# A two-tile transformer kernel: routing in four parts, more sums on TensorE, longer turns, moved landing places

**Trace summary.** How to read it: one execution, slowest core, us unless ns; L and a number is a source line. 1 busy time by engine, 2 the same in 40 slices (tenths; PEclk the granted TensorE clock), 3 DMA queues, 4 the chain that set the end, 5 groups by cost and what they waited for, 6 DMA issues and landing times.

```text
span 2904.8 us, 21247 instructions
## 1 busy us (share of the span) xinstructions
PE 2368.7 (82%) x7967; PEld 1401.1 (48%) x7967; DVE 1773.0 (61%) x1916; ACT 825.0 (28%) x1122; POOL 734.5 (25%) x522
## 2 busy tenths in 40 slices
PE   8989999989888898689999989778948503777776
PEld 6877778777764335234444445564413201222222
DVE  6868788886777737423323336795474897444444
ACT  5767677766562103010000011221110001000100
POOL 0000000000001116111111112574124686445543
PEclk9999999999999999999999999769979857999999
DMA  7969999987288999999999999999979999999998
GB/s 281 364 245 370 367 362 372 365 296 266 103 303 323 403 379 387 421 422 421 421 422 421 422 385 407 402 376 390 412 250 368 422 422 422 422 422 422 421 421 344
DMA packets 158913, 1077.81 MB, mean 371 GB/s; under 512 B 17355, under 2 KB 25707, under 8 KB 30812
## 3 DMA queue, kind: packets, MB, share of 16 engines
q1 hardware_dynamic: 84876, 539.30, 47.5%
q0 software_dynamic: 73936, 537.17, 45.5%
HBM read 1074.25 MB, written 2.15 MB: 371 GB/s over the span
## 4 chain that ended last, share of the span: by engine, by line
DMA 44%; PE 33%; DVE 10%; POOL 4%; ACT 4%; issue 4%; SPq 0%; DVEq 0%; ACTq 0%; POOLq 0%
DMA ring<-in_weights_dram 16%; PE ps L615 14%; DMA row<-in_peer_v_dram,expert 9%; PE ps L601 6%; DMA ring<-in_peer_v_dram,expert 6%; PE ps L1047 5%; DMA kv_mem<-in_weights_dram 5%; DMA row<-in_peer_u_dram,expert 4%; DVE w_lo L1463 4%; POOL row L2104 3%; DVE resid L1618 3%; PE ps L606 3%; DMA work<-in_weights_dram 3%; ACT w_hi L1063 3%; POOL ring L2104 1%
## 5 line engine op out<-in xcount | busy, mean ns | idle before, releaser
L1592 DVE CUSTOM_DVE_ANT_0 row<-row,xn 128x2048 f32<-128x2048 f32 x218 | 498.2, 2290 | 634.4 <-PE ps L615 402.7
L2104 POOL DMA_INDIRECT row<-in_peer_u_dram,expert x218 | 283.7, 1301 | 1570.6 <-PE ps L615 876.1
L1463 DVE TENSOR_TENSOR w_lo<-ring,w_hi 128x2048 fp32r<-128x2048 f32 (+2 forms) x196 | 435.6, 2227 | 119.7 <-ACT w_hi L1063 89.1
L615 PE MATMUL ps<-ring,act 128*128 128x512 f32 (+2 forms) x1040 | 461.1, 594 | 43.0 <-DMA ring<-in_weights_dram 41.5
L1047 PE MATMUL ps<-row,act 128*128 128x512 f32 x672 | 314.1, 615 | 126.2 <-DMA row<-in_peer_v_dram,expert 125.0
L2104 POOL DMA_INDIRECT row<-in_peer_v_dram,expert x198 | 308.4, 1558 | 429.6 <-DVE resid L1618 225.0
L1063 ACT ACTIVATE w_hi<-ring 128x2048 fp32r<-128x2048 f32 (+2 forms) x196 | 365.9, 1867 | 174.7 <-DMA ring<-in_weights_dram 132.6
L1618 DVE SCALAR_TENSOR_TENSOR resid<-row,route,resid 128x2048 f32<-128x2048 f32 x114 | 267.8, 2349 | 128.5 <-DMA row<-in_peer_v_dram,expert 64.6
L615 PEld LDWEIGHTS ps<-ring,act 128*128 128x128 f32 x1040 | 194.2, 193 | 285.7 <-issue 206.9
L1047 PE MATMUL ps<-ring,act 128*128 128x512 f32 x320 | 152.9, 623 | 187.3 <-ACT act L1176 135.1
L1047 PEld LDWEIGHTS ps<-row,act 128*128 128x128 f32 x672 | 125.4, 195 | 313.9 <-issue 247.2
(11 more groups left out here) (226 smaller groups left out, 2573.0 us busy)
## 6 DMA issues: line engine op xcount, KB each, us to landing
ring<-in_weights_dram SPq DMA_DIRECT2D x334, 1024.0 KB, 7.4
resid<-in_weights_dram SPq DMA_DIRECT2D x56, 1024.0 KB, 7.0
kv_mem<-in_weights_dram SPq DMA_DIRECT2D x56, 1024.0 KB, 22.0
work<-in_weights_dram SPq DMA_DIRECT2D x22, 1024.0 KB, 21.7
hid<-in_weights_dram SPq DMA_DIRECT2D x12, 1024.0 KB, 11.4
ring<-in_weights_dram SPq DMA_DIRECT2D x14, 816.0 KB, 6.8
kv_mem<-bias_rows SPq DMA_DIRECT2D x4, 1024.0 KB, 14.0
row<-in_peer_u_dram,expert POOLq DMA_INDIRECT x218, 15.2
```

The source lines that it names most:

```text
L615: mm = e.matmul(ps[bank][:, :m], x[:, k, :], landed(n)[:, at + c:at + c + m], start=begin, stop=ends and k == ks[-1][0], **nochk)
L1463: e.tensor_tensor(unit(w_lo, n), landed(n), unit(w_hi, n).bitcast(F32), ALU.subtract).then_inc(*lo_split.tick(n))
L1592: e.tensor_tensor_reduce(out=row[:, :], in0=row[:, :], in1=xn[:, :], scale=1.0, scalar=0.0, op0=ALU.mult, op1=ALU.add, accum_out=hidden[:, ...
L2104: e.indirect_dma_start(rows[s][:, :], None, tables[which], bass.IndirectOffsetOnAxis(ap=expert[:, t, j:j + 1], axis=0)).then_inc(row_in[s] ...
```

**Timings so far.**

- time, median of three runs: 2904.06 us (2893.74 to 2908.29)
- the profiled execution's own time: 2906.92 us
- its span in the profile: 2904.8 us
- TensorE busy: 2368.7 us (82%)
- VectorE busy: 1773.0 us (61%)
- ScalarE busy: 825.0 us (28%)
- GpSimd busy: 734.5 us (25%)
- bytes moved: 1077.81 MB, mean 371 GB/s
- share of the chain that ended last: DMA 44%, TensorE 33%, VectorE 10%, GpSimd 4%

**Task.**

```
q = (xt @ wq).reshape(T, PEER_HEADS, 2, PEER_QDIM // 2)
s1, s2 = einsum('thd,nd->thn', q[:, :, 0], subkeys[0]), einsum('thd,nd->thn', q[:, :, 1], subkeys[1])
v1, i1 = top_k(s1, 16); v2, i2 = top_k(s2, 16)
cand = (v1[..., :, None] + v2[..., None, :]).reshape(T, PEER_HEADS, 256)
sc, ci = top_k(cand, 16)
idx = take(i1, ci // 16) * 128 + take(i2, ci % 16)
gate = softmax(sc)
h = gelu(einsum('cd,chkd->chk', xc, u[idx]))
out = einsum('chk,chkd->cd', gate * h, v[idx])
```

**Modification.**

- The routing of a tile is cut into four parts of two heads each instead of two of four. A gather waits for the part with its own slot. For the second tile the first part is stepped through beside the last four units of the last projection (11 steps each, where it was 6 of the larger half), and the other parts between the slots.
- Of the first tile's sums the last 40 are done by TensorE instead of the last 32.
- 27 rows of the first tile alternate with rows of the second instead of 18, and the ring's buffers may be used for rows from the start of that stretch.
- The weighted x of the second tile (`plain_x(1)`) is made behind the first tile's last sums instead of before them.
- The load of the second tile's x is issued three units later, landing places are in use for other stretches, and two bias loads are issued four units later.

```diff
--- before.py
+++ after.py
@@ -1,4 +1,5 @@
 from contextlib import ExitStack
+from itertools import chain
 
 import concourse.bass as bass
 import numpy as np
@@ -313,8 +314,10 @@
         pos_f = region(8320, 2 * HALF, TOPK)
         top = region(8448, HALF, TOPK)
         slot_f = region(8512, 3, HS)
-        cand_of = [region(5120 + 1024 * h, HALF, TOPK * TOPK) for h in range(2)]
-        onehot_of = [region(5120 + 1024 * h, HS, TOPK) for h in range(2)]
+        PARTS, PH = 4, PEER_HEADS // 4
+        PS = PH * TOPK
+        cand_of = [region(5120 + 512 * i, PH, TOPK * TOPK) for i in range(PARTS)]
+        onehot_of = [region(5120 + 512 * i, PS, TOPK) for i in range(PARTS)]
 
         first, cuts, pieces, sizes, places = weight_plan(panels_of)
         T1 = first[1, ("qkv", 0)]
@@ -325,9 +328,9 @@
         places_in += [kv_mem[:, i, :] for i in (0, 1, 3)] + [hid32[:, :, :].rearrange("p k q -> p (k q)")]
         X1_LANDING, ROUTE_LANDING, KV_LANDING, HID_LANDING = 3, 4, (5, 6, 7), 8
         landing_times = {X1_LANDING: (0, first[0, ("wq", 0)]),
-                         ROUTE_LANDING: (first[1, ("wo", 0)], first[1, ("kv",)]),
-                         HID_LANDING: (first[1, ("kvb",)], len(sizes))}
-        landing_times.update({s: (first[1, ("in", 0)], first[1, ("kv",)]) for s in KV_LANDING})
+                         ROUTE_LANDING: (first[1, ("wo", 0)], first[1, ("kvb",)]),
+                         HID_LANDING: (first[1, ("kv",)] + RING + 2, len(sizes))}
+        landing_times.update({s: (first[1, ("in", 0)], first[1, ("kvb" if s == KV_LANDING[1] else "kv",)]) for s in KV_LANDING})
         slot_of, use_of, previous, last_user, uses = [], [], [], [-1] * len(places_in), [0] * len(places_in)
         for n in range(len(sizes)):
             s = min((i for i in range(len(places_in)) if i < RING or landing_times[i][0] <= n < landing_times[i][1]),
@@ -508,8 +511,8 @@
         DOTTED_AT = [list(slot_steps)[int(np.argmax(made >= (half + 1) * HS))] for half in range(2)]
 
 
-        AHEAD, IN_TURNS = HS + 8, 18
-        PE_TILES = [list(range(96, SLOTS)), [j for j in range(SLOTS) if j < SLOTS - AHEAD or j % 2]]
+        AHEAD, IN_TURNS = HS + 8, 27
+        PE_TILES = [list(range(88, SLOTS)), [j for j in range(SLOTS) if j < SLOTS - AHEAD or j % 2]]
         diag = [act32[:, k, :] for k in range(DK)]
         PE_BANKS = [(0, 1, 2, 3), (4, 5, 6, 7)]
         LAST_ADDED = [("banks", t, 3) for t in range(TT)]
@@ -530,7 +533,8 @@
 
         row_slot, row_turn, row_before, row_last = [], [], [], [None] * NROWS
         for n in range(len(row_order)):
-            s = min(range(NROWS if n >= 2 * SLOTS else NSPLIT + NLOW), key=lambda i: (-1 if row_last[i] is None else row_last[i]))
+            s = min(range(NROWS if n >= 2 * SLOTS - IN_TURNS else NSPLIT + NLOW),
+                    key=lambda i: (-1 if row_last[i] is None else row_last[i]))
             row_slot.append(s)
             row_before.append(row_last[s])
             row_turn.append(row_slot.count(s))
@@ -1156,7 +1160,7 @@
 
                 cols = slice(half * HS, (half + 1) * HS)
                 q.wait_ge(*dotted.at((t, (half + 1) * HS - 1)))
-                q.wait_ge(*route_cut.at((t, half)))
+                q.wait_ge(*route_cut.at((t, 2 * half + 1)))
                 q.wait_ge(*inverted.at(("n4", t)))
                 e.activation(route[:, t, cols], route[:, t, cols], ACT.Exp).then_inc(*route_exp.tick((t, half)))
                 e.activation(hidden[:, t, cols], hidden[:, t, cols], ACT.Gelu_apprx_tanh,
@@ -1536,53 +1540,53 @@
                         e.match_replace(row, v8, row, LOWEST).then_inc(*q.step())
                         yield
 
-            def route_half(t, half):
-                for i in range(2):
-                    q.wait_ge(*score_copied.at((t, half, i)))
-                for r in range(2 * HALF):
-                    yield from top16(scores[:, half * 2 * HALF + r, :], best[:, r, :], top_pos[:, r, :])
-                cand, onehot = cand_of[half], onehot_of[half]
-                pair = best[:, :, :].rearrange("p (h a) i -> p h a i", a=2)
+            def route_part(t, part):
+
+                q.wait_ge(*score_copied.at((t, part // 2, part % 2)))
+                for r in range(2 * PH):
+                    yield from top16(scores[:, part * 2 * PH + r, :], best[:, r, :], top_pos[:, r, :])
+                cand, onehot = cand_of[part], onehot_of[part]
+                pair = best[:, :2 * PH, :].rearrange("p (h a) i -> p h a i", a=2)
                 cand4 = cand.rearrange("p h (i j) -> p h i j", j=TOPK)
                 q.wait_ge(*q.stepped())
-                e.tensor_tensor(cand4, pair[:, :, 0, :].unsqueeze(3).to_broadcast([P, HALF, TOPK, TOPK]),
-                                pair[:, :, 1, :].unsqueeze(2).to_broadcast([P, HALF, TOPK, TOPK]),
+                e.tensor_tensor(cand4, pair[:, :, 0, :].unsqueeze(3).to_broadcast([P, PH, TOPK, TOPK]),
+                                pair[:, :, 1, :].unsqueeze(2).to_broadcast([P, PH, TOPK, TOPK]),
                                 ALU.add).then_inc(*q.step())
                 yield
-                where = cand_pos[:, 0, :HS]
-                for h in range(HALF):
+                where = cand_pos[:, 0, :PS]
+                for h in range(PH):
                     yield from top16(cand[:, h, :], top[:, h, :], where[:, h * TOPK:(h + 1) * TOPK])
                 q.wait_ge(*q.stepped())
-                e.tensor_copy(pos_f[:, :, :], top_pos[:, :2 * HALF, :]).then_inc(*q.step())
-                posp = pos_f[:, :, :].rearrange("p (h a) i -> p h a i", a=2)
+                e.tensor_copy(pos_f[:, :2 * PH, :], top_pos[:, :2 * PH, :]).then_inc(*q.step())
+                posp = pos_f[:, :2 * PH, :].rearrange("p (h a) i -> p h a i", a=2)
                 oh4 = onehot.rearrange("p (h s) i -> p h s i", s=TOPK)
                 for a, (op, k) in enumerate(((ALU.logical_shift_right, 4), (ALU.bitwise_and, TOPK - 1))):
                     q.wait_ge(*q.stepped())
-                    e.tensor_scalar(cand_pos[:, 1, :HS], where, k, None, op).then_inc(*q.step())
+                    e.tensor_scalar(cand_pos[:, 1, :PS], where, k, None, op).then_inc(*q.step())
                     q.wait_ge(*q.stepped())
-                    e.tensor_copy(slot_f[:, a, :], cand_pos[:, 1, :HS]).then_inc(*q.step())
+                    e.tensor_copy(slot_f[:, a, :PS], cand_pos[:, 1, :PS]).then_inc(*q.step())
                     yield
                     q.wait_ge(*q.stepped())
-                    e.tensor_tensor(onehot, slot_f[:, a, :].unsqueeze(2).to_broadcast([P, HS, TOPK]),
-                                    iota.unsqueeze(1).to_broadcast([P, HS, TOPK]), ALU.is_equal).then_inc(*q.step())
+                    e.tensor_tensor(onehot, slot_f[:, a, :PS].unsqueeze(2).to_broadcast([P, PS, TOPK]),
+                                    iota.unsqueeze(1).to_broadcast([P, PS, TOPK]), ALU.is_equal).then_inc(*q.step())
                     yield
                     q.wait_ge(*q.stepped())
-                    e.tensor_tensor(oh4, oh4, posp[:, :, a, :].unsqueeze(2).to_broadcast([P, HALF, TOPK, TOPK]),
+                    e.tensor_tensor(oh4, oh4, posp[:, :, a, :].unsqueeze(2).to_broadcast([P, PH, TOPK, TOPK]),
                                     ALU.mult).then_inc(*q.step())
                     yield
                     q.wait_ge(*q.stepped())
-                    e.tensor_reduce(slot_f[:, a, :], onehot, AX.X, ALU.add).then_inc(*q.step())
+                    e.tensor_reduce(slot_f[:, a, :PS], onehot, AX.X, ALU.add).then_inc(*q.step())
                     yield
                 q.wait_ge(*q.stepped())
-                e.scalar_tensor_tensor(slot_f[:, 2, :], slot_f[:, 0, :], float(NKEYS), slot_f[:, 1, :],
+                e.scalar_tensor_tensor(slot_f[:, 2, :PS], slot_f[:, 0, :PS], float(NKEYS), slot_f[:, 1, :PS],
                                        ALU.mult, ALU.add).then_inc(*q.step())
                 q.wait_ge(*q.stepped())
-                e.tensor_copy(expert[:, t, half * HS:(half + 1) * HS], slot_f[:, 2, :]).then_inc(
-                    *chosen.tick((t, half)))
+                e.tensor_copy(expert[:, t, part * PS:(part + 1) * PS], slot_f[:, 2, :PS]).then_inc(
+                    *chosen.tick((t, part)))
                 yield
-                wt = route[:, t, half * HS:(half + 1) * HS].rearrange("p (h s) -> p h s", s=TOPK)
-                e.tensor_tensor(wt, top[:, :, :], top[:, :, 0:1].to_broadcast([P, HALF, TOPK]), ALU.subtract).then_inc(
-                    *route_cut.tick((t, half)))
+                wt = route[:, t, part * PS:(part + 1) * PS].rearrange("p (h s) -> p h s", s=TOPK)
+                e.tensor_tensor(wt, top[:, :PH, :], top[:, :PH, 0:1].to_broadcast([P, PH, TOPK]), ALU.subtract).then_inc(
+                    *route_cut.tick((t, part)))
                 yield
 
             def slot_dot(t, j):
@@ -1643,11 +1647,14 @@
                         slot_gates(t, 1)
 
             first_slots = slots(0)
```

(41 more changed lines are left out.)

**After the run.** The edit saved 0.96% of the run time.

With the change the kernel took 2876.47 us, the median of seven runs (2873.25 to 2889.64), against 2905.69 us before (2893.74 to 2916.09): a ratio of 0.9904, 95% interval 0.9884 to 0.9924, or 29 us faster. The profiled spans are 2874.1 and 2904.8 us.

The account below looks back on a forecast made before the run. The prediction took the transfers, at about 422 GB/s, as the bound, so only slices below that rate could gain. Routing 18 us, landing places 4 and earlier gathering 2 made 24 us: 2880 us, range 2862 to 2902.

Parts of the forecast that it names:

- The main cause: Second tile's routing: some 25 us of still low traffic where there were 60, saving about 18 us.
- The estimate of the routing: Second tile's first part: the steps of two heads take 18 us on VectorE, mostly beside the last projection.
- Two misread rows: Second tile: TensorE takes rows at 1.73 us each, faster than they arrive; transfers run at about 422 GB/s from 2179 us.
- The longer landing places: Slices 25 to 29, which lost 21 us together: longer landing places may give back 4 us, VectorE pacing the mixer.
- Earlier gathers in the first tile: First tile, slices 14 to 16, which lose only 17 us: earlier gathering gives about 2 us more.
- The feared loss: Last four units' routing holds up buffer-freeing slot work; later bias loads delay the mixer by 15 us; time ends at 2920.

**Why the prediction was right.**

The forecast was 2880 us (2862 to 2902), 24 us faster; measured were 2876 us and 29 us.

**The main cause, confirmed.** The prediction held that only gaps of the queues can be gained, and that the largest lies at the second tile's routing, where five buffers wait for VectorE's sums and the gathers wait for four heads; it put 18 us on it. With the traces cut at the 215th and the 270th of the 512 gathers, between which this routing lies, the stage took 170.3 us before and 149.6 after, 20.7 us of the 29 (two pairs of kernels that run the same instructions there differ by 1.6 and 1.1 us). Each of three parts of the change is needed. With four heads routed at a time again, the stage gave back 15.1 us and the kernel took 2901 us, 0.9984 of before; with eight sums back on VectorE 11.8 us and 2894; with 18 rows in turns 7.4 us and 2894. With two heads at a time but neither the sums nor the turns, 7.1 of the 20.7 us were left. The whole times rose by more than the stage, 25, 18 and 18 us; in the traces 4.7, 4.6 and 7.3 us of that lie ahead of the first instruction that differs.

**How they work together.** A gather needs a buffer, and a buffer comes free when the row in it has been used, by VectorE or by TensorE. VectorE did thirteen sums behind the projection, 4.3 us apart, and now does five, 3.6 us apart. TensorE's rows free buffers only at 3.43 us each, more than the 2.49 us in which one arrives; taking rows of the second tile in turns hides that, since VectorE frees the other half. With four heads put back in the changed kernel one gather waited 24.4 us for a sum; with two heads the longest wait is 11.7.

**What the parts alone are worth is in part open.** In the kernel before, which also routed four heads, no gather waited longer than 8.6 us for a sum there: one sum was done after every four routing steps, while the change finishes the first part ahead of the remaining sums. So the 15.1 us are what four heads cost in the new order, not what two heads would gain in the old one. The longer turns came with an earlier opening of the ring's three buffers (first used by the 230th gather instead of the 257th), and the weighted x of the second tile, 2.27 us of VectorE in the chain before, moved behind the sums. The order, the ring and the weighted x were not tested by themselves.

**The estimate of the routing, confirmed.** Two heads were to take 18 us, from half the tile sizes. In the trace they run from 2082.75 to 2106.06 with two sums of 2.34 us between them: 18.6 us. Some 17 of these 23 us, sums included, lie beside the last projection, whose matmuls end at 2100.2: mostly, as the prediction had it.

**Two misread rows.** The prediction had TensorE take rows at 1.73 us, 38.02 us for 22, faster than they arrive. A row is eight matmul records (the kernel before has 992 records for its 124 rows), so 88 are 11 rows, at 3.46 us: TensorE is slower than the queues (2.49 us a row at 422 GB/s). The sum survived because the longer turns cover most of it; with 18 in turns the stage was 7.4 us longer. The same row, rightly read, would have said what the longer turns are for. The prediction also put the start of the full rate at 2179 us; its own row has the slice from 2179 to 2251 at 368 GB/s, and it counted that slice as a loss a sentence later, so the sum is not touched.

**A term left out.** The move of the second tile's x was not in the sum. Before, that load held the weight queue for 11.0 us, until its place was free, and TensorE ran dry for 5.9 us. Moved three units later it waits 2.8 us. The stretch from the last weight unit ahead of the first tile's last projection to the 100th gather became 7.5 us shorter, and 9.5 us longer again with the load put back (2882 us in all). By itself its worth is not shown: moved alone in the kernel before the time fell by 8 us (2897.9, 0.9973, interval 0.9955 to 0.9991), but in the profiled execution that stretch took 686.9 us, before 686.2, and 8.3 us of the gain lie ahead of it.

**Two terms that came to nothing.** The longer landing places were to give 4 us: from the 100th to the 215th gather, where they act, the kernel took 601.9 us before and 603.2 after. The six kernels with the changed places took 602.7 to 608.1 there, the two without 601.9 and 601.8, so no gain is seen; the later bias loads act in the same stage, and the two were not separated. Earlier gathers in the first tile were to give 2: the first gather starts 25 us earlier, counted from the last unit ahead of the projection, but with the load of x put back the 100th is 2.1 us later than before. The slot work there is spread over the units, and the queues run at 422 soon after in either kernel. With four heads at a time in the changed order that stretch is 3.9 us longer than after, where kernels with the same instructions differ by up to 2.9.

**The feared loss did not come.** Bias loads issued later were to delay the mixer by 15 us; the stage that holds it, from the 100th to the 215th gather, is 1.3 us longer. The routing in the last four units did hold up the slot work: one gather waited 11.7 us for a sum just ahead of the window in which the queues are still at 200 GB/s (2100 to 2120).

So the mechanism of the main term was right, and the total came out as well as it did partly by luck: about 10 us that were missed (7.5 in the stretch with the load of x, 2.7 more at the routing) stood against 6 that were not there. Of the 30.7 us between the two profiled spans, 4.7 are no gain at all: they arose ahead of the first instruction that differs.

**What to carry to other kernels.**

In a stretch where the queues set the time, look for what frees a buffer: a slow consumer costs only where no other consumer frees buffers beside it, so mixing two streams can be worth as much as speeding up either. A load that must wait for its place holds the loads behind it in its queue (here for 11.0 us, with the transfers down to 106 GB/s in the kernel with the load put back); issue it where the place is already free. Count the records of one unit of work before dividing a group's time by it. When parts of a change are undone one at a time, check what else the setting moves.

**What the runs showed of the hardware.**

Up to the first tile's last projection the two kernels and the six variants of them run the same instructions, yet they reached it between 798.6 and 814.6 us. That spread of 16 us is over half of the gain, so a difference of two spans means little until both traces are cut at the same instructions.

After the change the queues held 421 to 422 GB/s from 2156 us on in every slice but the last, some 650 us. The Trainium skill, DMA: Bandwidth & Descriptors, "Where 436 GB/s comes from", says that for transfers from HBM the HBM side (~358 GB/s) binds. In this single-core run the trace differs from that sentence: the measured rate is above it, and the measurement decides.
